# A mixer and expert-lookup block on eight cores: one tile of token rows turned on TensorE instead of loaded, and two loads issued in another order

**Trace summary.** One profiled execution on the slowest core, in us unless ns is written; L12 is line 12 of the kernel. 1 busy time (PEld: TensorE's weight loads), 2 busy tenths in 40 slices (PEclk: granted clock), 3 DMA queues, 4 the chain that ended last, 5 costly groups with the idle time before them and its releaser, 6 DMA issues.

```text
span 323.6 us, 5582 instructions; the slowest of 8 cores (321.7 to 323.6 us)
## 1 busy us (share of the span) xinstructions
PE 213.7 (66%) x2234; PEld 134.2 (41%) x2234; DVE 180.0 (56%) x463; ACT 109.3 (34%) x295; POOL 98.7 (31%) x92
## 2 busy tenths in 40 slices
PE   8999989999999998954529225472244424433652
PEld 7999547968676875710107000250000000200331
DVE  2769996652510954399643794536965343443350
ACT  4777446332102222344622116131161211612123
POOL 5526000100100442555571534334242543350000
PEclk9999999999999999975567855597555555555596
DMA  7999999999999999999999999999999999999960
GB/s 172 320 281 355 338 328 345 335 298 336 328 336 334 306 312 331 341 331 353 335 341 339 348 342 321 319 338 334 344 334 336 346 339 342 336 339 316 331 229 19
DMA packets 20778, 102.84 MB, mean 318 GB/s; under 512 B 2696, under 2 KB 3632, under 8 KB 12816
## 3 DMA queue, kind: packets, MB, share of 16 engines
q0 software_dynamic: 9504, 67.11, 61.3%
q1 hardware_dynamic: 11104, 35.36, 33.9%
q10 hardware_dynamic: 144, 0.01, 0.0%
HBM read 102.22 MB, written 0.26 MB: 317 GB/s over the span
## 4 chain that ended last, share of the span: by engine, by line
DMA 43%; PE 28%; DVE 17%; issue 4%; POOL 3%; ACT 2%; SPq 2%; POOLq 1%; DVEq 0%
DMA rows<-in_w_experts,eidx 29%; DMA rows<-in_w_experts,half_idx 9%; DMA rope<-in_rope 4%; DVE rows L1022 4%; PE ps L1086 3%; PE ps L1325 3%; PE ps L1288 3%; PE ps L1370 3%; PE ps L1349 2%; PE ps L1246 2%; DVE kshift L765 2%; PE ps L1302 2%; PE ps L1311 2%; PE ps L1424 2%; PE ps L1179 1%
## 5 line engine op out<-in xcount | busy, mean ns | idle before, releaser
L1424 PE MATMUL ps<-rows,diag 128*32 128x256 f32 x512 | 60.6, 576 | 98.8 <-ACT diag L663 95.7
L1022 DVE SCALAR_TENSOR_TENSOR rows<-rows,hgd 128x1024 f32<-128x1024 f32 x64 | 77.8, 1225 | 75.2 <-DMA rows<-in_w_experts,eidx 72.9
L443 POOL DMA_INDIRECT rows<-in_w_experts,eidx x62 | 73.2, 1181 | 120.5 <-PE ps L1424 74.0
L1424 PEld LDWEIGHTS ps<-rows,diag 128*32 128x32 f32 x512 | 13.4, 135 | 141.4 <-ACT diag L663 136.3
L658 ACT ACTIVATE acts<-dots,stat 128x1 f32<-128x1 f32 x64 | 18.8, 293 | 115.9 <-DVE rows L1022 115.8
L663 ACT ACTIVATE diag<-gmask,acts 128x32 f32<-128x32 f32 x64 | 20.6, 321 | 2.1
L1370 PE MATMUL ps<-wb,hg_t 128*32 128x128 f32 x512 | 19.8, 309 | 0.3 <-issue 0.3
L1370 PEld LDWEIGHTS ps<-wb,hg_t 128*32 128x32 f32 x512 | 16.8, 127 | 4.6 <-issue 3.2
L946 DVE MAX8 topv<-ps 128x8 f32<-128x128 f32 x8 | 2.3, 290 | 17.3 <-PE ps L1381 17.3
L417 POOL TENSOR_TENSOR decay<-decay,r_bc 128x288 f32<-128x288 f32 (+1 forms) x2 | 2.2, 1076 | 30.1 <-DVE gt_rows L782 30.1
L612 ACT ACTIVATE pa<-ps,vecs 128x256 f32<-128x256 f32 x12 | 5.0, 470 | 14.4 <-PE ps L1311 7.3
(11 more groups left out here) (263 smaller groups left out, 425.4 us busy)
## 6 DMA issues: line engine op xcount, KB each, us to landing
wb<-in_w_blocks SPq DMA_DIRECT2D x52, 512.0 KB, 15.5
chunk_raw<-in_key_chunks SPq DMA_DIRECT2D x8, 400.0 KB, 8.3
xr<-in_x_rows SPq DMA_DIRECT2D x4, 512.0 KB, 12.9
xb_raw<-in_x_second SPq DMA_DIRECT2D x2, 512.0 KB, 13.1
rows<-in_w_experts,eidx POOLq DMA_INDIRECT x62, 31.8
rope<-in_rope SPq DMA_DIRECT2D x1, 272.0 KB, 14.4
x_res<-in_x_own SPq DMA_DIRECT2D x2, 128.0 KB
xo<-in_x_own_turned SPq DMA_DIRECT2D x1, 256.0 KB, 12.5
```

What stands on the lines that cost most here:

```text
L443: nc.gpsimd.indirect_dma_start(out=rows[j][:, :, :].rearrange("p a d -> p (a d)"), out_offset=None, in_=w_experts, in_offset=bass.Indirect ...
L1022: nc.vector.scalar_tensor_tensor(rows[j][:, 0, :], rows[j][:, 0, :], 1.0, hgd[w][:, :], ALU.mult, ALU.mult, accum_out=dots[:, u, k:k + 1]) ...
L1424: ins = nc.tensor.matmul(ps[tile32(a), w, 0:QUARTER], diag[:, n % DRING, :], rows[place_of(n)][:, 1, a * QUARTER:(a + 1) * QUARTER], start ...
```

**Old kernel.**

| | before |
|---|---|
| median of 3 runs | 325.0 us |
| profiled execution, its own time | 325.46 us |
| its span (slowest core) | 323.6 us |
| spans of the 8 cores | 321.7 to 323.6 us |
| TensorE busy | 213.7 us (66%) |
| VectorE busy | 180.0 us (56%) |
| ScalarE busy | 109.3 us (34%) |
| GpSimd busy | 98.7 us (31%) |
| bytes moved by DMA | 102.84 MB |
| HBM read | 102.22 MB |
| queue of the gathers | 67.11 MB, 61.3% of 16 engines |
| queue of the other loads | 35.36 MB, 33.9% of 16 engines |
| mean granted TensorE clock of the 8 cores | 0.759 to 0.777 |

**Task.**

```python
h = concat([meta, x])                                   # 528 x 1024
a = rmsnorm(h, norm1_w)
mq, mk, mv, mo, rq, rk, rv, rg, gates = split(a @ w_in)  # eight projections of 512, and 8 gate columns
h_m = mlstm_heads(mq, mk, mv, i_pre, f_pre)              # decayed scores times values, 4 heads of 128
ret = retention_heads(rotary(rq), rotary(rk), rv)        # 4 heads of 128
out_m = head_norm(sigmoid(mo) * h_m)
out_r = silu(rg) * head_norm(ret)
h = h + concat([out_m, out_r]) @ w_out
q = rmsnorm(h) @ peer_w_query                            # per token and head: two halves of 128
s = q_half @ sub_keys.T                                  # two times 128 scores, top 16 of each, top 16 of 256 sums
u, v = w_down[eidx], w_up[eidx]                          # 16 experts of 1024 + 1024 floats
h = h + sum(softmax(top) * gelu(u . x) * v)
return rmsnorm(h)[:, 16:]
```

**Patch.** The tile of rows that held tokens 0 to 127 behind the first 32 is no longer loaded. TensorE turns it, one 128x128 transpose behind each of the eight chunks, into one of three PSUM banks, and ScalarE copies it to `xr`. For that the identity is built earlier: the mask that it comes from is loaded on ScalarE's queue behind `vecs`, and GpSimd builds `join` and `ident` ahead of the cut tables. What waited for `vecs` now waits for both. Two loads change their place on SyncE: the row tile 2 goes ahead of the wait for `kb_done`, and the first four value blocks (`B_V`) go ahead of the wait for `q_done` and of the output gates' blocks (`B_O`).

```diff
+TURNED = 1
+TURN_BANKS = (5, 3, 2)
...
# SyncE
-                sp.dma_start(xr[:, t, :], x_rows[t, :, :]).then_inc(x_loaded[t // 2], 16)
+                sp.dma_start(xr[:, t, :], x_rows[t - TURNED, :, :]).then_inc(x_loaded[t // 2], 16)
...
-            sp.dma_start(consts[:, C_MASK:C_END], mask_in).then_inc(own_loaded, 16)
...
-            load_rows(0)
-            load_rows(1)
-            sp.dma_start(xo[:, :, :], x_own_turned).then_inc(turned_loaded, 16)
-            sp.dma_start(own_rope[:, :, :], own_rope_in).then_inc(turned_loaded, 16)
+            for t in range(TURNED, 2):
+                load_rows(t)
+            sp.dma_start(xo[:, :, :], x_own_turned).then_inc(x_loaded[0], 16)
+            sp.dma_start(own_rope[:, :, :], own_rope_in).then_inc(x_loaded[0], 16)
             for b in range(B_Q, B_MK):
                 load_block(b)
+            load_rows(2)
 
             sp.wait_ge(kb_done, 2)
             for b in range(B_MK, B_O):
                 load_block(b)
-            load_rows(2)
             load_rows(3)
+            for b in range(B_V, B_V + 4):
+                load_block(b)
             sp.wait_ge(q_done, 1)
             for b in range(B_O, B_V):
                 load_block(b)
-            for b in range(B_V, B_V + 4):
-                load_block(b)
             sp.wait_ge(qp_done, 4)
...
# GpSimd
-            pool.wait_ge(first_loaded, 16)
+            pool.wait_ge(first_loaded, 32)
+            mask = consts[:, C_MASK:C_MASK + Q]
+            nc.gpsimd.tensor_copy(join..., mask...)
+            nc.gpsimd.tensor_tensor(ident..., mask..., consts[:, C_QUARTER:C_END]..., ALU.mult).then_inc(tables_built, 1)
...
# ScalarE
             act.dma_start(vecs[:, :], vecs_in).then_inc(first_loaded, 16)
+            act.dma_start(consts[:, C_MASK:C_END], mask_in).then_inc(first_loaded, 16)
...
-                    act.wait_ge(first_loaded, 16)
+                    act.wait_ge(first_loaded, 32)
...
+            def keep_turned(k):
+                act.wait_ge(x_turned, k + 1)
+                nc.scalar.copy(xr[:, 0:TURNED, k * P:(k + 1) * P], ps[:, turn_at(k), 0:TURNED * P].rearrange("p (t n) -> p t n", n=P)).then_inc(x_copied, 1)
+
             for k in range(KD):
                 chunk(k)
+                if k > 1:
+                    keep_turned(k - 2)
+            keep_turned(KD - 2)
...
             for k in range(KD):
+                if k == 1:
+                    keep_turned(KD - 1)
                 second(k)
...
# TensorE, at the end of each chunk k, and ahead of the second keys' banks
+                if k == 0:
+                    pe.wait_ge(tables_built, 3)
+                if k > 2:
+                    pe.wait_ge(x_copied, k - 2)
+                for t in range(TURNED):
+                    ins = nc.tensor.transpose(ps[:, turn_at(k), t * P:(t + 1) * P], xa_raw[:, k, SMALL + t * P:SMALL + (t + 1) * P], ident)
+                ins.then_inc(x_turned, 1)
...
+                    if k == 0 and h in (0, 2):
+                        pe.wait_ge(x_copied, KD - 2 + h)
```

More of the change, by code:

```diff
@@ L246, in mixer_peer_kernel @@
         g_row = lambda k: vecs[:, V_GAIN + k:V_GAIN + k + 1]
-        first_loaded, wg_loaded, own_loaded, turned_loaded, rope_loaded, tables_built, late_loaded, stored = (
-            sem(n) for n in ("first_loaded", "wg_loaded", "own_loaded", "turned_loaded", "rope_loaded", "tables_built", "late_loaded", "stored"))
+        x_turned, x_copied, first_loaded, wg_loaded, own_loaded, rope_loaded, tables_built, late_loaded, stored = (
+            sem(n) for n in ("x_turned", "x_copied", "first_loaded", "wg_loaded", "own_loaded", "rope_loaded", "tables_built", "late_loaded", "stored"))
         chunk_loaded = [sem(f"chunk_loaded{n}") for n in range(8)]
@@ L290, in tile_cols, with turn_at @@
             return slice(0, SMALL) if t == 0 else slice(SMALL + (t - 1) * P, SMALL + t * P)
+        def turn_at(k):
+            return TURN_BANKS[k % 3]
         def wrapped(b):
@@ L390, in _ @@
             pool.wait_ge(tables_built, 2)
-            pool.wait_ge(first_loaded, 16)
+            pool.wait_ge(first_loaded, 32)
+            mask = consts[:, C_MASK:C_MASK + Q]
+            nc.gpsimd.tensor_copy(join.rearrange("p (a q) -> p a q", q=Q), mask.unsqueeze(1).broadcast_to([P, HEADS, Q]))
+            nc.gpsimd.tensor_tensor(ident.rearrange("p (a q) -> p a q", q=Q), mask.unsqueeze(1).broadcast_to([P, HEADS, Q]),
+                                    consts[:, C_QUARTER:C_END].unsqueeze(2).broadcast_to([P, HEADS, Q]), ALU.mult).then_inc(tables_built, 1)
             slot = lambda w, rows: vecs[rows, V_SLOT + w:V_SLOT + w + 1]
@@ L395, in _ @@
                 nc.gpsimd.tensor_scalar(to, columns[CUT_ROWS, cols], slot(w, CUT_ROWS), CUT, ALU.is_gt, ALU.mult)
+            pool.wait_ge(tables_built, 3)
             pool.wait_ge(rope_loaded, 16)
@@ L399, in _ @@
             nc.gpsimd.tensor_scalar(rope[half:P, 1, :], rope[0:half, 1, :], -1.0, None, ALU.mult).then_inc(tables_built, 1)
[L400 to L405, removed]
+            pool.wait_ge(tables_built, 4)
             for w in range(WAVES):
@@ L481, in row_roots @@
             def row_roots(c):
-                act.wait_ge(x_loaded[c], (48, 32)[c])
+                act.wait_ge(x_loaded[c], (80 - 16 * TURNED, 32)[c])
+                act.wait_ge(x_copied, KD)
                 for t in ((0, 1, 2), (3, 4))[c]:
@@ L503, in _ @@
                                      bias=vecs[:, V_START + w:V_START + w + 1], scale=vecs[:, V_RATE:V_RATE + 1])
-            act.wait_ge(own_loaded, 64)
+            act.wait_ge(own_loaded, 48)
             for w in range(WAVES):
@@ L738, in chunk @@
                 if k == 0:
-                    dve.wait_ge(first_loaded, 16)
+                    dve.wait_ge(first_loaded, 32)
                 nc.vector.scalar_tensor_tensor(xa_l[:, k, :], xa_raw[:, k, :], g_row(k), xa_h[:, k, :].bitcast(F32), ALU.mult, ALU.subtract).then_inc(xa_lo, 1)
@@ L796, in sum_gates @@
                 last.then_inc(g_up, 1)
-            dve.wait_ge(tables_built, 3)
+            dve.wait_ge(tables_built, 4)
             turn_keys(0, 0)
@@ L802, in _ @@
             turn_keys(0, 3)
-            dve.wait_ge(turned_loaded, 32)
+            dve.wait_ge(x_loaded[0], 80 - 16 * TURNED)
             nc.vector.tensor_tensor(xo[:, :, :], xo[:, :, :], vecs[:, V_GAIN:V_GAIN + KD].unsqueeze(2).broadcast_to([P, KD, NQ]), ALU.mult).then_inc(xo_done, 1)
@@ L1611 @@
         "in_x_small": np.ascontiguousarray(tokens[:SMALL]),
-        "in_x_rows": np.ascontiguousarray(tokens[SMALL:].reshape(4, P, D)),
+        "in_x_rows": np.ascontiguousarray(tokens[SMALL + TURNED * P:].reshape(4 - TURNED, P, D)),
     }
```

**Outcome.** The edit hardly moved the run time (+0.39%).

The changed kernel is slightly slower. Its median is 326.56 us in 20 runs (324.76 to 327.19). Against the kernel before the ratio is 1.0039 with a 95% interval of 1.0024 to 1.0054, or 1.3 us of 325.0 us. (The ratio leaves out executions in which one die ran at a lower clock; the kernel before had many of those, and its plain median of 20 runs, 330.42 us, is no measure of the change.) The forecast was 323.6 us, a ratio of 0.9957.

The account below looks back on a forecast made before the run. The kernel was taken to be bound by the bytes its DMA engines move: 325.0 us less 1.6 us for 0.524 MB gives 323.4, with 0.2 us taken back for a short gap: 323.6 us, range 322.4 to 325.2 us.

Parts of the forecast that it names:

- bound by what its DMA engines move: Whole kernel: DMA busy nine tenths or more in nearly every slice, at some 335 GB/s; 0.524 MB less is 1.6 us.
- should go through to the last landing: Later loads and gathers wait behind the bytes ahead, so the 1.6 us gain reaches the end: 325.0 to 323.4 us.
- The eight transposes: Added TensorE work, priced at 1.02 us from eight such transposes in the profile before.
- the later start: Splits wait for two loads and the first transpose for the identity: an estimated 0.5 to 1 us.
- The 1.3 us in which TensorE idles at 42 to 46 us: Idle time to take up most of TensorE's 1.5 to 2 us delay, so under 1 us arrives in the mixer.
- The tightest place is at 93.5 us: Where the output gates' products release the last eight blocks singly; some 2 us left, 0.2 us taken back for a gap.
- a sum of bytes at one place: At 93.5 us, bytes issued and moved: about 1.4 to 1.8 MB outstanding, 4 to 5 us of transfer.
- The strongest way to end slower: TensorE's delay passes whole, 2 us or more; queue dry at 94 us and before first gathers, over 3 us: some 327 us.
- The two moved loads: Loads moved on SyncE: only keep the queue filled while TensorE is later; they remove no bytes.

**Why the prediction was wrong.**

The forecast was 323.6 us, 1.4 us under 325.0, a ratio of 0.9957; measured was a ratio of 1.0039 (1.0024 to 1.0054), 1.3 us over. The main cause: TensorE came later to the points at which it releases loads, and by more on some cores than on others, and the DMA queue ran dry behind it. DMA time lost in the two thin stretches (30 to 46 and 92 to 122 us) rose from 0.2 to 2.4 us in the mean of the cores and from at most 0.9 us on any core to 5.2 us on the slowest, which is more than the bytes had saved. The largest single source of that lateness in the changed kernel's slowest core is that all of the first work was made to wait for a second small load, the mask. It landed 4.6 to 8.0 us after its issue, and TensorE started up to 3.4 us later than on a good core. With the mask loaded the same way but waited for late, the ratio to the kernel before fell from 1.0062 to 1.0031 on one chip and from 1.0045 to 1.0019 on another, each pair with intervals that overlap.

That is 0.3 points of the 0.8 between forecast and result, so the wait isn't the whole cause. On the second of these chips taking out the eight transposes and their copies too gave 1.0005 (0.9988 to 1.0023), 0.14 points less, which is not resolved. What was left, 0.524 MB less and the two loads in their new places, should by the forecast have been at 0.995, and it wasn't: its gain of 1.1 us showed on cores with a granted clock of 0.75 or more and not on the slowest ones, at 0.72 to 0.74. Whether that remainder had a part on the chip of the result, where nearly all cores were at 0.75 or more, no run shows.

- The kernel was said to be bound by what its DMA engines move, so that 0.524 MB less is 1.6 us less. The mechanism held for the kernel before. With the tile not loaded at all and nothing else changed (it was filled with ones), cores took 1.3 us less (320.80 ± 0.21 against 322.07 ± 0.14 us), which the error doesn't tell from 1.6. What failed is that this gain "should go through to the last landing": it does so only where the queue is never empty. In the changed kernel the cores that started early took 320.2 and 320.3 us, where the fastest before took 321.7 us.
- The eight transposes were priced at 1.02 us, as eight such transposes took in the kernel before. Right in size. The chain shows 0.11 us for each between the chunks' products, 0.9 us in all, and taking transposes and copies out brought the first query product forward by 0.6 us in the mean (35.9 to 35.3 us). It made single cores 0.6 us faster.
- "I add an estimated 0.5 to 1 us for the later start." This is the term that failed. The first high part of the tokens, which TensorE's first product needs, came 1.8 us later in the mean (5.3 to 7.1 us) and at 9.2 us on the worst core, where the worst before was 7.0. I priced a wait by an average, where the time is that of the slowest of eight cores. The wait also had a second price. On core 5, the slowest, TensorE stood idle for 3.46 us, its granted clock was 0.51 at 10 to 12 us and 0.64 at 12 to 14 us, and its products came 1.16 us to a group of four instead of 0.69 to 0.77. Cores 1, 6 and 7 fell to 0.50 as well; in the kernel before one core had such slow products, after an idle time of 2.41 us. By its page "TensorE: Matmul & The Clock Gate", Part 1, the Trainium skill has an idle or cold array at a half-rate clock of 1.2 GHz, and the trace agrees with 0.51. The wait, the clock and the transposes together put the first query product, TensorE's first work behind `kb_done`, at 36.8 us at the latest before and 40.0 us after.
- The 1.3 us in which TensorE idles at 42 to 46 us were to take up most of the delay. This slack is there: on core 5 the first query product came 5.8 us later (34.2 to 40.0 us) and the output gates' first product 3.8 us later (67.4 to 71.2 us). But the loads released by `kb_done` come ahead of it, near 34 us, and no later slack helps them. SyncE's wait there grew from 9.5 to 15.4 us on core 5.
- "The tightest place is at 93.5 us." Wrong place for the result. On no core was more than 0.6 us lost between 92 and 108 us in the changed kernel's profile. (Only on the chips on which cores ran at a granted clock of 0.72 to 0.74 did it show: there such cores of the changed kernel lost 2.0 to 3.4 us in that stretch.) The queue ran dry at 34 to 42 us (DMA share 0.65 and 0.45 on core 5), and at 110 to 118 us (0.79 and 0.77), where the first gathers are out and the next wait for TensorE. A row for that was in the trace before: at 110 to 114 us the share was 0.84 on core 5. The prediction went by one core and by a sum of bytes at one place.
- The strongest way to end slower was put as TensorE's delay passing on whole, 2 us or more, and the queue running dry at 94 us and again before the first gathers, some 327 us. In kind that is what happened, and nearly in size (326.56 us), but at 34 to 42 us in place of 94, and 327 us lay outside the range that was given.
- The two moved loads were to keep the queue filled while TensorE is later. With them put back, late cores had a DMA share of 0.72 to 0.82 at 30 to 46 us, and in the changed kernel cores as late had 0.83 to 0.94. So they help there, and can't make up for the worst cores (0.76 and 0.77).

That a 26 KB load takes so long is hardly a matter of its bytes, which at 335 GB/s would be 0.1 us (an estimate). Its rows are 208 bytes, and it runs beside the 400 KB chunks that SyncE issues at the same time; `vecs`, issued just ahead of it with 11.5 KB, took 3.2 to 5.2 us, and 2.7 to 6.0 us in the kernel before. The reason itself is not shown. By its page "DMA: Bandwidth & Descriptors", section "Queues, rings and completion order", the Trainium skill has each DMA engine go round between its queues a packet at a time, so a small load gets its turn only between packets of the large ones. The trace agrees in so far as the landing took 4.6 to 8.0 us; no run here loaded the mask with the chunks held back. The section "Specifications" of the same page puts the smallest transfer for line rate at 512 bytes, and the mask's rows are under it; no run here had it with longer rows.

What stays open: why the kernel without the early wait, and even without the transposes, was no faster than the kernel before on two chips. (On another chip, with the identity made without the mask, cores at a granted clock of 0.75 or more took 321.37 ± 0.30 us against 322.07 ± 0.14.) At a TensorE clock of 0.72 to 0.74 the kernel with fewer bytes, the new order of the loads and no transposes kept none of the gain (327.67 ± 0.16 against 327.45 ± 0.10 us), while the old order with the tile left out kept 1.3 us on another chip. The new order or the mask's load on ScalarE's queue may cost there; no run tells them apart. With the old order put back into the changed kernel the ratio was 0.9993 (0.9945 to 1.0042), which decides nothing.

**What to carry to other kernels.**

This DMA-bound kernel gained by fewer bytes only where its queue never emptied. So before pricing bytes, list every place where loads wait for an engine, look at the DMA share there on all cores, and ask what a microsecond of lateness does in each. Don't put one more small load into the wait that starts the first product; the slowest of eight cores pays its worst landing, and TensorE may pay once more in clock. Where a small constant can be made on an idle engine (here an identity from an iota, 0.55 us for its comparison), make it there. Here that gave back 0.3%, and was still not enough to come under the kernel before (1.0031 and 1.0019).

**What the runs showed of the hardware.**

- Loads of 11.5 and 26 KB issued in the first 1.2 us, while 400 KB loads ran from another queue, landed after 3.2 to 5.2 us and after 4.6 to 8.0 us in the changed kernel, and differently from core to core in one execution.
- TensorE idle for 3.46 us at the start came back at a granted clock of 0.51. Cores 1, 6 and 7 fell to 0.50 as well, with products of 1.16 to 1.31 us to a group in their first chunks, after idle times of 2.18, 2.09 and 3.25 us; cores 0, 2, 3 and 4, idle for 0.32 to 1.53 us, stayed at 1.00. The slowest three cores of the changed kernel were 5, 7 and 1 (324.0, 323.9 and 323.4 us), but core 6 took 321.9 us, and the one core of the kernel before that fell so took 321.8 us: the low clock alone doesn't make a slow core.
- A 128x128 float32 transpose put between float32r products added 0.11 us to TensorE's chain, though its own record shows 0.27 us.
- Three chips gave medians of 329.9, 327.9 and 330.5 us for the same kernel before, and on two of them pairs of cores ran at 0.72 to 0.74 of the clock. Effects of 0.3% could be read only within one chip. On the chip with the median of 327.9 us the cores of one die had a granted clock of 0.81 in 20 to 30 us in the profiled execution without the early wait, those of the other 1.00.
